# One wide product for the first gated feed-forward, and lower splits of weight chunks on GpSimd

**Profile.** One profiled execution on the slowest core, in us unless ns is written; L12 is line 12 of the kernel. 1 busy time (PEld: TensorE's weight loads), 2 busy tenths in 40 slices (PEclk: granted clock), 3 DMA queues, 4 the chain that ended last, 5 costly groups with the idle time before them and its releaser, 6 DMA issues.

```text
span 1019.8 us, 18671 instructions
## 1 busy us (share of the span) xinstructions
PE 1003.1 (98%) x7220; PEld 932.5 (91%) x7220; DVE 760.3 (75%) x1017; ACT 573.4 (56%) x820; POOL 6.6 (1%) x20
## 2 busy tenths in 40 slices
PE   7999999999999999999999999999999999999997
PEld 6999999999999999977899999999998898888886
DVE  7576655557766656787778877778877888888886
ACT  6543454445544445657866555555646675666665
POOL 0000000000000000000000000000020000000000
PEclk9999999999999999999999999999999999999999
DMA  8645566556665564354464666674324574766651
GB/s 300 211 147 184 184 204 199 171 165 200 199 206 180 191 205 181 128 204 128 167 198 124 189 185 185 186 211 143 125 63 104 166 223 136 216 191 192 191 158 76
DMA packets 191265, 178.87 MB, mean 175 GB/s; under 512 B 17444, under 2 KB 169586, under 8 KB 191218
## 3 DMA queue, kind: packets, MB, share of 16 engines
q1 hardware_dynamic: 191074, 177.96, 56.5%
q10 hardware_dynamic: 144, 0.26, 0.1%
HBM read 177.15 MB, written 1.05 MB: 175 GB/s over the span
## 4 chain that ended last, share of the span: by engine, by line
PE 88%; DVE 5%; ACT 3%; DMA 2%; issue 1%; SPq 0%; DVEq 0%; ACTq 0%
PE psum L623 17%; PE psum L625 17%; PE psum L624 17%; PE psum L825 13%; PE psum L827 7%; PE psum L630 4%; PE psum L632 4%; PE psum L631 4%; DVE whl L1763 2%; ACT whl L1267 1%; DMA raw<-da_w_qkv 1%; DMA raw<-mla_w_o 1%; PE psum L973 1%; PE psum L957 1%; DMA x_rows<-x 1%
## 5 line engine op out<-in xcount | busy, mean ns | idle before, releaser
L1763 DVE TENSOR_TENSOR whl<-raw,whl 128x2048 fp32r<-128x2048 f32 (+2 forms) x145 | 298.2, 2061 | 79.0 <-ACT whl L1267 78.4
L1267 ACT ACTIVATE whl<-raw 128x2048 fp32r<-128x2048 f32 (+2 forms) x145 | 248.3, 1716 | 77.5 <-DMA raw<-w_ff 29.1
L623 PE MATMUL psum<-hT,whl 128*128 128x256 f32 (+1 forms) x784 | 219.9, 280 | 1.0 <-DVE hT L1838 1.0
L624 PE MATMUL psum<-hT,whl 128*128 128x256 f32 (+1 forms) x784 | 218.9, 279 | 0.0
L625 PE MATMUL psum<-hT,whl 128*128 128x256 f32 (+1 forms) x784 | 218.9, 279 | 0.0
L825 PE MATMUL psum<-hT,whl 128*128 128x512 f32 x608 | 213.0, 391 | 0.1
L827 PE MATMUL psum<-hT,whl 128*128 128x256 f32 x608 | 171.4, 282 | 0.0
L623 PEld LDWEIGHTS psum<-hT,whl 128*128 128x128 f32 (+1 forms) x784 | 147.1, 188 | 1.5 <-issue 0.7
L624 PEld LDWEIGHTS psum<-hT,whl 128*128 128x128 f32 (+1 forms) x784 | 147.2, 188 | 0.1
L625 PEld LDWEIGHTS psum<-hT,whl 128*128 128x128 f32 (+1 forms) x784 | 147.1, 188 | 0.0
L623 PE MATMUL psum<-lat,whl 128*128 128x256 f32 (+1 forms) x512 | 144.1, 281 | 0.3 <-DVE whl L1763 0.3
(11 more groups left out here) (258 smaller groups left out, 1583.0 us busy)
## 6 DMA issues: line engine op xcount, KB each, us to landing
raw<-w_ff SPq DMA_DIRECT2D x32, 1024.0 KB, 5.6
raw<-w_in SPq DMA_DIRECT2D x24, 1024.0 KB, 5.1
raw<-ffn_w_up SPq DMA_DIRECT2D x44, 512.0 KB, 5.1
q_sb<-ffn_w_up SPq DMA_DIRECT2D x44, 512.0 KB, 5.1
raw<-da_w_qkv SPq DMA_DIRECT2D x12, 1024.0 KB, 5.2
q_sb<-ffn_w_down SPq DMA_DIRECT2D x22, 512.0 KB, 3.8
raw<-ffn_w_down SPq DMA_DIRECT2D x22, 512.0 KB, 3.8
raw<-w_proj_a SPq DMA_DIRECT2D x4, 1024.0 KB, 5.2
```

Source lines behind the costliest of these rows:

```text
L623: mm(dst, weight(n, 0, cols, kt, c0, m), hi, start=start, stop=False, skip_group_check=True)
L624: mm(dst, weight(n, 0, cols, kt, c0, m), lo, start=False, stop=False, skip_group_check=True)
L1267: fn(whl[:, slot, 0, 0:w], landing(n)[:, 0:w], ACT.Copy).then_inc(hi_ready, 1)
L1763: tt(whl[:, slot, 1, 0:w], landing(n)[:, 0:w], whl[:, slot, 0, 0:w].bitcast(F32), ALU.subtract).then_inc(lo_ready, 1)
```

**Old kernel.**

- time, median of 3 runs: 1020.29 us (1019.63 to 1021.06)
- the profiled execution's own time / its span: 1021.66 us / 1019.8 us
- TensorE products, busy: 1003.1 us, 98% of the span
- TensorE weight loads, busy (beside the products): 932.5 us, 91%
- VectorE busy: 760.3 us, 75%
- ScalarE busy: 573.4 us, 56%
- GpSimd busy: 6.6 us, 1%
- TensorE's granted clock: 0.999 of full speed
- TensorE's share of the chain that ended last: 88%

**Reference program.**

```python
def conv_ffn(h, w_up, conv_w, conv_b, w_down):      # w_up 1024 x 5632, w_down 2816 x 1024
    u = h @ w_up
    c = causal_depthwise_conv(u, conv_w) + conv_b   # 3 taps
    g, val = jnp.split(c, 2, axis=-1)
    return (jax.nn.silu(g) * val) @ w_down

for i in range(2):
    h = rms_norm(x, attn_norm_g[i])
    x = x + (diff_attention if i == 0 else mla_attention)(h, ...)
    h = rms_norm(x, ffn_norm_g[i])
    x = x + conv_ffn(h, ...)
```

**Change tried.** The stage l = 1 joins the stages that make one product of 512 columns and one of 256. GpSimd makes the low parts of the down chunks in both gated feed-forwards, of chunk N_MLA + 1 (the second of the second attention) and of the first two chunks of that attention's output weights; VectorE leaves those out and waits for lo_ready in their place. Two instructions of ScalarE change places at the first attention, and VectorE's splits at the second attention are spread anew.

```diff
-        WIDE = (0, 2)
+        WIDE = (0, 1, 2)
...
+            take_columns(0, 0)
             split_hi(n + 2)
-            take_columns(0, 0)
...
         @block.gpsimd
         def _(pool):
+            def split_lo(n, i=0):
+                pool.wait_ge(hi_ready, i * RING + (n + 1))
+                pool.wait_ge(lo_ready, i * RING + n)
+                w = chunk_words(n)
+                nc.gpsimd.tensor_tensor(whl[:, n % RING, 1, 0:w], landing(n)[:, 0:w], whl[:, n % RING, 0, 0:w].bitcast(F32),
+                                        ALU.subtract).then_inc(lo_ready, 1)
+
+            def down_splits(n0):
+                split_lo(n0 + 3)
+                split_lo(n0 + 5)
+                with pool.Fori(0, FB // 2 - 3) as i:
+                    split_lo(n0 + 7, i)
+                    split_lo(n0 + 9, i)
+                for m in range(2 * FB - 4, 2 * FB):
+                    split_lo(n0 + m)
+
+            down_splits(N_FFN0)
+            split_lo(N_MLA + 1)
             pool.wait_ge(kpe_ready, 1)
...
+            split_lo(N_WO2)
+            split_lo(N_WO2 + 1)
+            down_splits(N_FFN1)
...
                     def split(k):
-                        if k < len(ahead):
+                        if k < len(ahead) and not (l > 0 and is_down(ahead[k] + (i * RING if isinstance(i, int) else 0))):
+                            if l > 0:
+                                dve.wait_ge(lo_ready, i * RING + (n0 + ahead[k]))
                             split_lo(n0 + ahead[k], i)
...
-                    split_lo(n0 + 2 * units)
-                    split_lo(n0 + 2 * units + 1)
+                    if l == 1:
+                        dve.wait_ge(lo_ready, N_MLA)
+                        split_lo(N_MLA)
...
+            dve.wait_ge(lo_ready, N_MLA + 2)
             split_lo(N_MLA + LEAD)
...
                 if c == 1:
                     next_query(1)
+                    split_lo(N_UQ + 1 + LEAD)
...
-                if c < 8:
+                if 1 < c < 6:
                     split_lo(N_UQ + c + LEAD)
             normalise_pair(7)
+            dve.wait_ge(lo_ready, N_WO2 + 2)
             split_lo(N_WO2 + LEAD)
```

**Effect.** Run time went up by 6.1%.

The kernel after takes 1082.46 us (median of 4 runs, 1081.20 to 1083.21) against 1020.25 us for the kernel before: a ratio of 1.0608, 95% interval 1.0590 to 1.0626, so 6% slower.

The account below looks back on a forecast made before the run. TensorE was taken to set the pace; 0.06 us saved in each of 22 blocks gives about 1.3 us, all else about nothing. Forecast 1018.9 us, 1.4 us or 0.14% less, range 1016.0 to 1022.5 us.

Parts of the forecast that it names:

- GpSimd shutting VectorE out: Gated feed-forwards: GpSimd's 3.2 us a block fully block VectorE, 9.1 us a block against 8.3, 35 us slower, 1055 us; chance 0.13.
- What is added does not lie on the path: Gated feed-forwards: the wide form's extra ScalarE copy and VectorE pass a block leave TensorE without idle time.
- The forecast's sum: VectorE's time a block if shut out: 0.86 x 8.3 - 1.2 + 3.2 = 9.1 us; 35 us over 44 blocks.
- the double of a copy: GpSimd's split of 1,024: by estimate 1.6 us from its copies, twice that if a second input doubles it.
- brings nothing in the steady state: Gated feed-forwards: relieving VectorE of the down chunks' lower splits, 1.21 us each, gains nothing in the steady state.
- 0.06 us a unit: First gated feed-forward: fewer weight loads in the wide form save TensorE 0.06 us for each of 22 blocks, about 1.3 us.
- under 1 us either way: Second attention: the three moved splits win or lose under 1 us; TensorE idles 0.89 of 50 us there.

**Why the prediction was wrong.**

**The main cause.** While GpSimd executes a split (the subtraction that makes a chunk's low part), an instruction of VectorE with both operands in SBUF does not proceed; it waits until GpSimd is done. With GpSimd's splits cut to 8 columns, all orders and waits kept, the kernel took 1020.51 us, 0.9999 of the time before, against 1082.46 us with full splits. In the steady units of the gated feed-forwards the pass that scales h, both of whose operands lie in SBUF, grew from 0.69 to 2.18 us, and the unit from 8.40 (first) and 8.36 us (second) to 9.26 us. Not only that pass is held: beside GpSimd's splits the convolution's taps, the attention's passes over prob and the normalisation's passes, all with SBUF operands alone, grew too, while the passes that read PSUM did not.

**The step that failed: the moved splits were taken to lie off the path, and GpSimd shutting VectorE out was given 0.13.** Under "What is added does not lie on the path" the forecast was right for the wide form's own copy and pass (unit 8.35 us with the wide product alone) and wrong for GpSimd's splits. It held the hold to be possible, named its size, and bet against it, saying that no overlap in the trace of before shows it. But one does. At the second attention GpSimd's 16 copies met two of VectorE's splits of 768 columns (timeline, kernel before):

```profile
748.76 0.96 DVE L1763 TENSOR_TENSOR whl<-raw,whl 128x768 fp32r<-128x768 f32 x1
748.80 6.38 POOL L1745 COPY k_sb<-hf 64x256 f32<-64x256 f32 x16 [748.35 <-DVE hf L2300]
...
752.72 3.26 DVE L1763 TENSOR_TENSOR whl<-raw,whl 128x768 fp32r<-128x768 f32 x1 [0.50 <-ACT whl L1267]
```

The split that began during the copies took 3.26 us and ended 0.80 us after the last of them; the other seven of its size in that trace took 0.94 to 0.96 us. The Trainium skill's page "SBUF — State Buffer", section "Who interferes with whom", states that a VectorE instruction with two SBUF inputs contends with a GpSimd instruction that reads SBUF. Here the trace agrees: 2.18 against 0.69 us for such a pass, while the passes with one operand in PSUM took 0.68 to 0.69 us in all 44 units, 38 of them beside a split of GpSimd. With that row in the trace the hold was the likeliest case, not one of 0.13.

**The price given to that case was near for a unit, by luck.** The forecast's sum was busy time: VectorE's work less the split it loses plus 3.2 us of GpSimd, 9.1 us a unit, 1055 us in all. Measured were 9.26 us and 1082.46, and two errors made up for each other. The hold was put too high: GpSimd's split took 2.5 us, not 3.2 (the double of a copy had been the upper estimate), and only 1.5 us of that falls on VectorE, because in its first 0.9 us VectorE is still at an instruction begun earlier and then at one that reads PSUM. And VectorE's waits were left out, but busy time is not the row that counts. From one scaling pass to the next VectorE goes through a closed row of work and waits that hang on its own results: from the pass to the taps, then Silu on ScalarE, the gating product z, the split of the next up chunk, the low part of z and the sum from PSUM. With GpSimd's splits cut to 8 columns that row is 7.8 us by the distances of the starts (2.11 to the taps, 2.06, 0.35, 2.20, 0.34, 0.72), under TensorE's 8.34; early in the stage, where TensorE does not yet hold VectorE back, units of that kernel do follow each other at 7.79 us. The hold lengthens the first step to 3.59 us, the row becomes 9.26, and TensorE waits 0.65 us before each up product for VectorE's split. By the distances of its starts it loses 0.9 us there: 0.93 instead of 0.12 us to the first up product, and 0.45 instead of 0.35 to the second. The steady units make up 38.7 us of the loss, near the 35 of the forecast's sum; what it left out is some 10 us in the first and last units, 7.5 us around the second attention, and 4 us before and behind.

**Taking the down splits off VectorE won nothing in the steady state.** The forecast said that relieving VectorE of 1.21 us a unit "brings nothing in the steady state", and that held, for a sharper reason than the one given. The split had stood between the scaling pass and the taps, where VectorE must wait for ScalarE's convolution anyway: before, in the second stage, the taps came 2.11 us after the pass with the split in between and 0.28 us of waiting; without it they come 2.11 to 2.12 us after, with 1.42 us of waiting. The removed work was filling a wait, so it gave no room to pay for the hold. At the ends of the stage it is another matter: with the wide product alone the kernel took 1023.54 us, with the whole change and 8-column splits 1020.51. What takes off these 3 us, the shorter row of splits or the other rearrangements of the change, no run tells.

**The wide product gains nearly what was forecast for the unit, and loses it at the ends.** Forecast was 0.06 us a unit, 1.3 us in all; with the wide product as the only change the unit went from 8.40 to 8.35 us. But that kernel took 1023.54 us, 1.0031 (1.0020 to 1.0041) of the time before: TensorE waited 1.7 us for a split at the start of the stage and 1.5 us longer for h behind its end, and from its last wait before the stage to its first product behind it the profile shows 200.7 instead of 198.3 us. The forecast had priced only the steady state. So some 2 of the measured 3 us are seen in the profile; the rest was not traced, and why the ends have no room is not shown.

**The wide form makes the hold costly.** GpSimd's splits with the narrow form in the first stage gave 1061.19 us, 21 us less than with the wide form. The narrow form scales h straight out of PSUM, so the pass that follows the up split does not collide, and GpSimd's 2.54 us end inside VectorE's waits for TensorE and ScalarE: unit 8.48 us. The wide form needs a second pass with both operands in SBUF just there. By the scale passes of this stage, 165.4 us before, the wide product alone gives 167.5, GpSimd's splits alone 169.6, and both together 190.9 us.

**The second attention lost, not "under 1 us either way".** Three splits of 4.5 us each on GpSimd against 2.3 us on VectorE cost 9.7 us (1072.79 us with them back on VectorE): they held two pairs of passes over prob, 5.33 and 4.01 us instead of 1.03, and TensorE waited for each, 6.1 us in all; the first of the three held two instructions of the normalisation, 3.27 us instead of 0.87. The whole growth of the stretch between the feed-forwards is theirs: 126.3 us before, 133.8 after, 125.2 with the three on VectorE.

**What stays open.** At the ends of the stages the hold, GpSimd's own slower split and a fall of TensorE's clock stand together; of the 10 us there and the 4 us before the first and behind the last scale pass no run gives each its share. All of them go when GpSimd's splits are short.

**What to carry to other kernels.**

An engine that looks idle is not free room if its work holds up the engine that it is to relieve: look at which instruction of the relieved engine will run beside the moved one, and where its operands lie. Before you say that no trace shows such a hold, go through every instruction of the one engine that runs beside the other's and compare its length with that of its like; a mean or a sum by stretch hides a single 3.26 us among 0.95 us. Before work is moved off an engine, look at whether it fills a wait; then moving it shortens nothing, and there is no gain to pay for what the move costs. Price such a move by the closed row of dependent steps of one unit, waits included, against the pacing engine's time, not by summed busy time.

**What the runs showed of the hardware.**

GpSimd subtracts 1024 columns of float32 on 128 partitions in 2.38 to 2.54 us, 2048 in 4.53 to 4.56 in the kernel after, and 8 in 0.20 to 0.35; VectorE takes 1.21 and 2.29 us for the first two. The Trainium skill's page "GPSIMD Engine Reference", section "Elementwise — side-by-side cycle accounting", gives 4497 ns for an addition of 2048, and the trace agrees.

The hold is a wait for the end of GpSimd's instruction, not a slower pace: the scale pass that began at 644.22 us lay beside GpSimd's split for 1.62 us and ended 0.55 us after it, and the one shown here lay beside its split for 1.16 us only and ended 0.55 us after it too (timeline, kernel after; the split ends at 729.52).

```profile
727.12 2.40 POOL L1748 TENSOR_TENSOR whl<-raw,whl 128x1024 fp32r<-128x1024 f32 x1 [3.14 <-ACT whl L1267]
...
728.36 1.72 DVE L2058 TENSOR_TENSOR conv_in<-conv_in,rstd 128x512 f32<-128x512 f32 x1
```

All 36 held scale passes ended 0.55 to 0.56 us after GpSimd's split. A VectorE instruction already under way when GpSimd's begins is not held (the low part of z, L2086, 0.42 us). GpSimd's split is the longer one then: 2.50 to 2.53 us where such an instruction, with both operands in SBUF, was under way as it began, 2.38 to 2.41 us where none was.

TensorE's granted clock fell after TensorE had waited 3.99 us; in the steady stretch, with waits of 0.65 us a unit, it stayed at 1.00. Timeline of the kernel after, two neighbouring wide products after such a wait and two at the lower clock:

```profile
569.20 0.50 PE L825 MATMUL psum<-hT,whl 128*128 128x512 f32 x1 [3.99 <-DVE whl L1787]
...
570.00 0.39 PE L825 MATMUL psum<-hT,whl 128*128 128x512 f32 x1
570.35 0.49 PE L825 MATMUL psum<-hT,whl 128*128 128x512 f32 x1
570.85 0.63 PE L825 MATMUL psum<-hT,whl 128*128 128x512 f32 x1
571.50 0.63 PE L825 MATMUL psum<-hT,whl 128*128 128x512 f32 x1
...
574.00 0.39 PE L825 MATMUL psum<-hT,whl 128*128 128x512 f32 x1
```

A weight tile's two products take 0.35 us at 2.4 GHz and 0.65 us from 570.85 on, at 1.2 GHz, until 574.00 (the profile grants 0.52 of full speed in that stretch); the five tiles between cost 3.15 us instead of 1.73. Over the span the granted clock fell from 0.999 to 0.985 of full speed, and with the 8-column splits it was 0.998. So some of the loss at the ends of the stages is idle time that was paid twice.
